# Expert weights split into fp32r parts for gate and up, with new buffers, a new load order and x1 kept in DRAM

### What is the reference?

```python
D_MODEL, SEQ, N_EXPERTS, TOP_K_IN_GROUP, D_EXPERT, MOE_BLOCK = 1024, 2048, 32, 2, 512, 128

def expert_block(args):
    xb, e = args
    a = xb @ w_gate[e]
    u = xb @ w_up[e]
    return (jax.nn.silu(a) * u) @ w_down[e]

out = lax.map(expert_block, (buf.reshape(n_blocks, MOE_BLOCK, D), block_e))
y_sorted = out.reshape(P, D)[dest] * w_sorted[:, None].astype(h.dtype)
y = jax.ops.segment_sum(y_sorted, tok_sorted, num_segments=T)
...
x = x + gt_a * rms_norm(mixed, g_post_attn[l])
h = rms_norm(x, g_pre_ffn[l]) * (1.0 + sc_f) + sh_f
y = hierarchical_moe(h, w_group[l], b_group[l], w_router[l], b_router[l], w_gate[l], w_up[l], w_down[l])
x = x + gt_f * rms_norm(y, g_post_ffn[l])
```

### What was edited?

Gate and up weights are loaded raw into one buffer each. VectorE splits them, half a piece at a time, into a high part in fp32r and the rest; TensorE forms high x high, high x low and low x high, three fp32r matmuls for each fp32 matmul before. The block's rows are split likewise, their rest formed in PSUM by a product with minus the identity (`x_rest`). The down products stay in plain fp32 and read a single raw buffer. SP reloads gate and up of the next expert ahead of down of the present one. The copies out of PSUM go to ScalarE, the product of gate and up to GpSimd, and the gather is issued ahead of the scatter of the block before. x1 is stored to DRAM in merge and loaded again in combine.

```diff
@@ load_expert -> load_piece @@
-def load_expert(eng, a, t, e, slot, free=lambda name: None):
-    for name, at, rows, cols in (("w_gate", W_GATE, KT, F), ("w_up", W_UP, KT, F), ("w_down", W_DOWN, FT, D)):
-        free(name)
-        eng.dma_start(t.weights[:, slot, at:at + rows * cols].rearrange("p (k n) -> p k n", n=cols), ...
+PIECES = ("w_gate", "w_up", "w_down")
+SPLIT = PIECES[:2]
+PIECE = KT * F
+CHUNKS = 2
+CHUNK = PIECE // CHUNKS
+def load_piece(eng, a, t, e, name):
+    rows = D if name != "w_down" else F
+    eng.dma_start(t.raw[name][:, :].rearrange("p (k n) -> p k n", k=rows // P),
+                  a[name][0, bass.ds(e, 1)].rearrange("a (p k) n -> p (a k) n", p=P)).then_inc(t.s_raw[name], 16)
@@ merge, SP: x1 of each 128 rows goes to DRAM @@
+                def store(i, b):
+                    sp.wait_ge(s["x1_steps"], 2 * i + 2)
+                    sp.dma_start(t.x1[bass.ds(i * P, P), :], x1_[b][:, :]).then_inc(s_x1[b], 16)
                     sp.wait_ge(s["h2_steps"], 2 * i + 2)
                     sp.dma_start(t.h2[bass.ds(i * P, P), :], h2[:, :]).then_inc(s["h2_stored"], 16)
@@ route, SP @@
-                for e in range(2):
-                    load_expert(sp, a, t, e, e)
+                for name in PIECES:
+                    load_piece(sp, a, t, 0, name)
@@ experts, SP @@
-                with sp.Fori(1, EXPERTS // 2) as pair:
-                    for b in range(2):
-                        e = pair * 2 + b
-                        prev = sp.value_load(t.cum_prev[0:1, bass.ds(e, 1)], min_val=0, max_val=MAX_BLOCKS)
-                        load_expert(sp, a, t, e, b, lambda name: sp.wait_ge(s[reader[name]], prev))
+                def reload(e, name):
+                    sp.wait_ge(s_split[name], e * CHUNKS)
+                    load_piece(sp, a, t, e, name)
+                def reload_down(e):
+                    ended = sp.value_load(t.cum_blocks[0:1, bass.ds(e, 1)], min_val=1, max_val=MAX_BLOCKS)
+                    sp.wait_ge(s["down_product"], ended)
+                    load_piece(sp, a, t, e, "w_down")
+                reload(1, "w_gate")
+                reload(1, "w_up")
+                with sp.Fori(1, EXPERTS - 1) as e:
+                    reload(e + 1, "w_gate")
+                    reload(e + 1, "w_up")
+                    reload_down(e)
+                reload_down(EXPERTS - 1)
@@ experts, GpSimd @@
+                def multiply(g):
+                    pool.wait_ge(s["gate_activated"], g + 1)
+                    pool.wait_ge(s["up_copied"], g + 1)
+                    pool.wait_ge(s["hidden_turned"], g)
+                    pool.tensor_tensor(hid[:, :], gate[:, :], up_sb[:, :], ALU.mult).then_inc(s["hidden"], 1)
...
-                with pool.Fori(0, total) as g:
-                    fetch(g + 2)
-                    (store of block g)
+                with pool.Fori(1, total) as g:
+                    multiply(g)
+                    fetch(g + 2)
+                    send(g - 1)
@@ experts, TensorE @@
+                def x_rest(g):
+                    for h in range(2):
+                        pe.wait_ge(s["x_hi"], 2 * g + h + 1)
+                        pe.matmul(xtp[h][:, :], minus[:, :], xT_hi[:, h * TPB:(h + 1) * TPB, :].rearrange("p b n -> p (b n)"),
+                                  start=False, stop=True, skip_group_check=True).then_inc(s["x_rest"], 1)
+                def products(bank, name, xs, cols, lo, n, ready):
+                    steps = PIECE // cols
+                    hi, lo_ = w_hi[name], w_lo[name]
+                    for k in range(steps):
+                        if ready is not None and k % (steps // CHUNKS) == 0:
+                            pe.wait_ge(s_split[name], ready[k // (steps // CHUNKS)])
+                        at = slice(k * cols + lo, k * cols + lo + n)
+                        pe.matmul(bank[:, :], xs[0][:, k, :], hi[:, at], start=(k == 0), stop=False)
+                        pe.matmul(bank[:, :], xs[0][:, k, :], lo_[:, at], start=False, stop=False)
+                        mm = pe.matmul(bank[:, :], xs[1][:, k, :], hi[:, at], start=False, stop=(k == steps - 1))
+                    return mm
...
-                    gate_product(g, slot, loads)
+                    ready = ready_for(g)
+                    loads = down_ready(g - 1)
                     turn_hidden(g - 1)
-                    up_product(g, slot, loads)
+                    gate_product(g, ready)
+                    up_product(g, ready)
                     turn(g + 1)
-                    down_product(g - 1, last, last_loads)
+                    down_product(g - 1, 0, loads)
+                    x_rest(g + 1)
+                    down_product(g - 1, 1, loads)
@@ experts, ScalarE (takes over the copies that VectorE had) @@
+                    copy_hidden(g - 1)
                     activate(g)
-                    copy_x(g + 1)
+                    copy_up(g)
+                    split_x(g + 1)
                     copy_y(g - 1)
@@ experts, VectorE (now splits weights only) @@
+                def split_piece(e, name, blocks=None):
+                    dve.wait_ge(t.s_raw[name], e * 16 + 16)
+                    if blocks is not None:
+                        dve.wait_ge(s[reader[name]], blocks)
+                    for c in range(CHUNKS):
+                        at = slice(c * CHUNK, (c + 1) * CHUNK)
+                        dve.tensor_copy(w_hi[name][:, at], t.raw[name][:, at]).then_inc(s_hi[name], 1)
+                        dve.wait_ge(s_hi[name], e * CHUNKS + (c + 1))
+                        dve.tensor_tensor(w_lo[name][:, at], t.raw[name][:, at], w_hi[name][:, at].bitcast(F32), ALU.subtract
+                                          ).then_inc(s_split[name], 1)
...
+                with dve.Fori(1, EXPERTS) as e:
+                    ended = blocks_upto(e)
+                    for name in SPLIT:
+                        split_piece(e, name, ended)
@@ combine: x1 comes back from DRAM @@
+                for i in range(NB):
+                    sp.dma_start(x1[i][:, :], t.x1[i * P:(i + 1) * P, :]).then_inc(s_x1[i], 16)
...
+                    if i + NB < TB:
+                        sp.dma_start(x1[i % NB][:, :], t.x1[(i + NB) * P:(i + NB + 1) * P, :]).then_inc(s_x1[i % NB], 16)
...
-                    dve.tensor_tensor(res[i % NR][:, :], res[i % NR][:, :], t.x1[:, i, :], ALU.add).then_inc(s_out, 1)
+                    dve.wait_ge(s_x1[i % NB], 16 * (i // NB + 1))
+                    dve.tensor_tensor(res[i % NR][:, :], res[i % NR][:, :], x1[i % NB][:, :], ALU.add).then_inc(s_out, 1)
```

More of the change, by code:

```diff
@@ L1046, in merge @@
         h2 = p.sb("h2", [P, D])
+        x1_ = [p.sb(f"x1_{i}", [P, D]) for i in range(2)]
         h2T = p.sb("h2T", [P, KT, P])
@@ L1061, in merge @@
         s_raw = [p.sem(f"m_w_out_loaded{i}") for i in range(RAW)]
+        s_x1 = [p.sem(f"m_x1_stored{i}") for i in range(2)]
         AHEAD = 2
@@ L1118, in _ @@
                     load_mixed(i)
-                with sp.Fori(0, TB - 1 - AHEAD) as i:
-                    load_mixed(i + (AHEAD + 1))
-                    load_x(i + 1)
+                def store(i, b):
+                    sp.wait_ge(s["x1_steps"], 2 * i + 2)
+                    sp.dma_start(t.x1[bass.ds(i * P, P), :], x1_[b][:, :]).then_inc(s_x1[b], 16)
                     sp.wait_ge(s["h2_steps"], 2 * i + 2)
                     sp.dma_start(t.h2[bass.ds(i * P, P), :], h2[:, :]).then_inc(s["h2_stored"], 16)
-                for i in range(TB - 1 - AHEAD, TB):
+                LAST = TB - 1 - AHEAD
+                with sp.Fori(0, LAST // 2) as pair:
+                    for b in range(2):
+                        i = pair * 2 + b
+                        load_mixed(i + (AHEAD + 1))
+                        load_x(i + 1)
+                        store(i, b)
+                for i in range(LAST // 2 * 2, TB):
+                    if i < LAST:
+                        load_mixed(i + (AHEAD + 1))
                     if i + 1 < TB:
                         load_x(i + 1)
-                    sp.wait_ge(s["h2_steps"], 2 * i + 2)
-                    sp.dma_start(t.h2[i * P:(i + 1) * P, :], h2[:, :]).then_inc(s["h2_stored"], 16)
+                    store(i, i % 2)
                 sp.wait_ge(s["h2_stored"], 16 * TB)
+                for b in range(2):
+                    sp.wait_ge(s_x1[b], 16 * TB // 2)
             @block.tensor
@@ L1273, in step @@
                     dve.wait_ge(s["reciprocals"], 2 * i + 1)
+                    if not isinstance(i, int) or i >= 2:
+                        dve.wait_ge(s_x1[b], (i - b) * 8)
+                        dve.wait_ge(s["x1_squares"], i - 1)
                     dve.scalar_tensor_tensor(out=x1, in0=o[:, :], scalar=rr[:, 0:1], in1=t.row["gate_attn"][:, :],
@@ L1325, in route @@
         gap, egap, dsum = (tile(n, TB) for n in ("gap", "egap", "dsum"))
-        E1, E2, off, rank = (row[:, h * TB * E:(h + 1) * TB * E].rearrange("p (t e) -> p t e", e=E)
```

(166 more changed lines are left out.)

32 lines of the change are left out of this document (8 added, 24 removed).

### What does the profiler show before the change?

The page is one execution under the profiler, slowest core; times in us unless marked ns, Lnnn a source line. Parts: engine busy times, 40 slices in busy tenths (PEclk is TensorE's granted clock), DMA queues, the critical chain, the costliest instruction groups (busy, mean ns, idle before and its releaser), DMA issues. The chain is left out here.

```text
span 3347.6 us, 43156 instructions
## 1 busy us (share of the span) xinstructions
PE 2919.6 (87%) x13535; PEld 2036.5 (61%) x13537; DVE 1212.5 (36%) x2830; ACT 914.6 (27%) x1637; POOL 209.7 (6%) x299
## 2 busy tenths in 40 slices
PE   5779999996999999999978994898989798899990
PEld 2457778884777789889867873443444344444440
DVE  2433231111897866756644555000000000000007
ACT  2321121111666654444443430000001000011104
POOL 0011110000000000000000000010101010011011
PEclk9989999997999999999989995998999899999995
DMA  8412223325333322322023324556564555644527
GB/s 293 170 64 97 92 88 107 105 100 158 90 100 93 84 71 85 85 76 81 25 72 112 111 84 175 227 202 249 200 236 179 227 227 234 238 161 177 199 83 301
DMA packets 128817, 481.78 MB, mean 144 GB/s; under 512 B 18236, under 2 KB 34652, under 8 KB 115104
## 3 DMA queue, kind: packets, MB, share of 16 engines
q1 hardware_dynamic: 105392, 389.57, 33.1%
q0 software_dynamic: 21168, 81.96, 6.7%
q10 hardware_dynamic: 2112, 8.39, 0.6%
HBM read 388.03 MB, written 91.83 MB: 143 GB/s over the span
## 5 line engine op out<-in xcount | busy, mean ns | idle before, releaser
L421 PE MATMUL prj_acc<-h_hi,prj_w_hi 128*128 128x512 f32 x800 | 329.4, 412 | 40.6 <-DVE prj_w_lo L598 30.3
L1614 PE MATMUL ex_yp<-ex_weights,ex_hidT 128*128 x752 | 358.0, 632 | 1.7 <-DVE ex_hidT L1683 1.7
L1590 PE MATMUL ex_gp<-ex_weights,ex_xT 128*128 x752 | 333.1, 596 | 1.8 <-ACT ex_xT L1648 1.8
L1597 PE MATMUL ex_up<-ex_weights,ex_xT 128*128 x752 | 330.5, 592 | 0.0
L421 PE MATMUL prj_acc<-h_hi,prj_w_lo 128*128 128x512 f32 x800 | 313.7, 392 | 0.0
L421 PE MATMUL prj_acc<-h_lo,prj_w_hi 128*128 128x512 f32 x800 | 313.2, 391 | 0.0
L880 PEld LDWEIGHTS fox_value<-unit_v,fox_probT 128*128 128x128 f32 x2176 | 271.7, 193 | 16.3 <-ACT fox_probT L910 6.1
L880 PE MATMUL fox_value<-unit_v,fox_probT 128*128 128x64 f32 x2176 | 276.8, 271 | 3.0 <-ACT fox_probT L910 2.6
L1614 PEld LDWEIGHTS ex_yp<-ex_weights,ex_hidT 128*128 128x128 f32 x752 | 150.9, 207 | 176.7 <-issue 176.7
L1590 PEld LDWEIGHTS ex_gp<-ex_weights,ex_xT 128*128 128x128 f32 x752 | 143.7, 191 | 182.9 <-issue 182.9
L1597 PEld LDWEIGHTS ex_up<-ex_weights,ex_xT 128*128 128x128 f32 x752 | 139.8, 191 | 157.8 <-issue 157.8
(11 more groups left out here) (260 smaller groups left out, 4186.1 us busy)
## 6 DMA issues: line engine op xcount, KB each, us to landing
ex_weights<-in_w_gate SPq DMA_DIRECT2D x32, 2048.0 KB, 12.8
ex_weights<-in_w_up SPq DMA_DIRECT2D x32, 2048.0 KB, 18.2
ex_weights<-in_w_down SPq DMA_DIRECT2D x32, 2048.0 KB, 8.8
mod_w_ada<-in_w_ada SPq DMA_DIRECT2D x12, 2048.0 KB, 7.8
prj_w_raw<-in_w_in POOLq DMA_DIRECT2D x24, 512.0 KB, 4.6
unit_q_hi<-q_hi_d SPq DMA_DIRECT2D x32, 384.0 KB, 4.7
unit_q_lo<-q_lo_d SPq DMA_DIRECT2D x32, 384.0 KB, 5.1
mod_xs<-in_x ACTq DMA_DIRECT2D x4, 2048.0 KB, 11.8
```

Of the source, the lines that this page charges most:

```text
L421: mm = pe.matmul(bank, a_[:, k, :], b_[:, k, rhs_cols], start=(k == 0 and a_ is w_hi[w] and b_ is h_hi), stop=(k == KT - 1 and a_ is w_lo[w]))
L1590: mm = pe.matmul(gp[:, :], xT[:, k, :], weight(slot, W_GATE, F, k, 0, F), start=(k == 0), stop=(k == KT - 1))
L1597: mm = pe.matmul(up[:, :], xT[:, k, :], weight(slot, W_UP, F, k, 0, F), start=(k == 0), stop=(k == KT - 1))
L1614: mm = pe.matmul(yp[h][:, :], hidT[:, k, :], weight(slot, W_DOWN, D, k, h * BANK, BANK), start=(k == 0), stop=(k == FT - 1))
```

### How fast was the old version?

| | before |
|---|---|
| median of 3 runs | 3348.29 us (3347.53 to 3348.93) |
| profiled execution | 3349.52 us, span 3347.6 us |
| mean granted TensorE clock | 0.938 |
| busy share of the span | PE 87%, PEld 61%, DVE 36%, ACT 27%, POOL 6% |
| HBM read and written | 388.03 MB and 91.83 MB, 143 GB/s over the span |
| TensorE busy in the gate, up and down groups | 333.1, 330.5 and 358.0 us |

### Faster or slower?

The kernel now needs 6.4% less time.

The kernel after takes 3135.16 us (3132.75 to 3136.37, 4 runs), the kernel before 3348.37 us (3347.53 to 3348.93, 4 runs) on the same chip: ratio 0.9363, 95% interval 0.9346 to 0.9379. That is 213 us less; the forecast was 128 us less, and the time lies near the low end of the range.

The account below looks back on a forecast made before the run. With starvation mostly gone, weight loads were to bound one-block experts and TensorE the other blocks: 17 x 27 + 30 x 19.5 = 1044 us, 150 gained, less about 12 and 5, net about -130: 3220 us, 8 in 10 between 3130 and 3310.

Parts of the forecast that it names:

- its sum: Whole kernel: expert stage 1044 us, 150 us gained; final stage adds about 12, start and x1 stores 5; net about -130.
- the passes: TensorE, gate and up: 48 fp32r passes per block at 0.23 us, 11.0 instead of 14.1 us; undisturbed block about 19.5 us.
- the gather: Expert stage: issued after the turn and a GpSimd multiply, it has some 18 instead of 14 us; its wait mostly goes.
- The starvation: Expert stage before: a starved block waits 5.8 us for the gather, takes 28.8 instead of 22.0; some 160 us in all.
- weight loads as the next bound: Expert stage: 7.3 MB per expert, slices seldom above 250 GB/s, so a one-block expert costs 25 to 29 us.
- the splits: VectorE, expert stage: 1.2 us per 1024 columns, about 19 us per expert, which just fit.
- combine: Final stage, VectorE busy 59.72 of 68 us: loading 8.4 MB of x1 adds about 12 us.
- Start and x1 stores: Outside the expert and final stages: the start and storing x1 cost some 5 us.
- The way to the other side: Expert changes: single-buffered down loads and splits in series lengthen each past 36 us; whole about 3400 us; slower given 0.08.

### Why was the prediction right, and where its sum was not?

**The main cause.** The 213 us come from two things in the expert stage, which went from 1180.7 to 950.4 us; reading x1 back took 16 us of the gain. In the kernel before, TensorE was starved at 16 of 47 blocks, for 5.2 to 6.0 us each, and for less at six more: the gather of its next rows was issued after the down products, right behind 6 MB of weight loads that left within 2 us. In one such block it landed 16.1 us later and was needed after 10.4. The starvation cost 140 us: the kernel before with its gather alone issued earlier took 3212 instead of 3351 us, its expert stage 1040.9 instead of 1180.7 us. About 94 us of that were the waits themselves; most of the rest was slower work after each. In that block, after 5.77 us of idle time, the granted clock was 0.50 (1.2 GHz) over the eight turns, which took 1.97 instead of 1.05 us, and 0.70 over the first 4 us of the down products; in the starved blocks these took 7.6 to 9.2 instead of 7.03 us. The other thing is the cheaper passes. With gate and up put back to plain fp32 products in the new kernel, the stage took 1067.6 us, 117 us more. Net of all that comes with them in the stage they are worth 90 us: the stage takes 1040.9 us with the gather alone issued earlier, 950.4 in the new kernel. The two passes per block that form the rest of x, about 0.45 us, take back 21 us of the 117.

**The two are tied.** The new kernel with the gather put back behind the scatter took 3314 us: all the rest of the change with a late gather is worth some 1%. A shorter block leaves a late gather less time (7.9 us in one block), and the waits after the first block rose from 94 to 143 us.

**In range, but not by its sum.** The forecast was 3220 us with a range down to 3130; 3135 lies 5 us inside it. The sum gave the expert stage 150 us of gain where 230 were measured, because it put in a bound, the loads of weights, that did not come. That the time fell inside the range is owed to its width, and so in part to luck.

**Right: the passes.** The forecast had 11.0 us per block for gate and up and a block of 19.5 us; the trace has 11.0 and 19.62.

**Right: the gather.** It said the earlier issue leaves some 18 us and the waits mostly go. In one block of the new kernel it leaves 16.5 us (issued at 2274.93, turned at 2291.4), the gather lands in 6.5 us (median), and no block after the first waits. The time left before the change had been put at 14 us; it was 10.4. The starvation had been put at 160 us, with 28.8 us for a starved block; it cost 140 us. The 28.8 us end before the slower down products that follow a wait; starved blocks behind one another took 29.7 to 31.1.

**Wrong: weight loads as the next bound.** The forecast read 250 GB/s off slices of the stage as if it were a ceiling, and charged 25 to 29 us to each expert of one block, 1044 us for the stage. The stage took 950.4 us. The slices showed what a stalled kernel asked for, averaged over bursts and pauses. The trace of the kernel before has 420 GB/s, with the DMA engines 99% busy, over 7.4 us in which weights and gather are under way, and the new kernel reaches 409 GB/s over a slice of 24.5 us. Experts of one block follow each other at 19.62 us in the new kernel (down loads at 2260.71 and 2280.33) and at 21.97 us in the fp32 kernel with the early gather. The Trainium skill's page "DMA: Bandwidth & Descriptors", section "Specifications", gives 435 GB/s as the fabric's ceiling. The 420 GB/s lie within 4% of it, so the trace agrees.

**Mis-sized: the splits.** The forecast took 1.2 us per 1024 columns for cast and subtraction alike, 19 us per expert. A cast of 2048 columns takes 1.22 us and a subtraction 2.29, 14.0 us per expert. Even so they held TensorE up at six changes of expert: these blocks are 15.5 us longer in all, 9.0 of them waits for the splits.

**Nearly right: combine.** Reading x1 back was put at 12 us; the stretch from the last down product to the end grew from 90.1 to 106.0 us. Start and x1 stores were put at 5 us; the first turn came 2 us earlier.

**The way to the other side** was single buffers and splits in series stretching each change of expert. It did not come, but it is real: with SP loading down first, then gate and up, the new kernel took 3472 us, slower than before, and TensorE waited 302.7 us for the split of gate.

### What carries over to other kernels?

Read a DMA limit from the busiest stretch with work outstanding, not from the mean of a stage that stalls: the mean says what was asked for. When a small gather starves an engine, look at what leaves just ahead of it; issuing it earlier, or spacing the loads, can be worth more than cheaper arithmetic (140 us here, against 90 us net). Cheaper arithmetic also shortens the time in which late data must land, so a fix of the order belongs with it.

### What did the runs show of the hardware?

VectorE's cast from float32 to fp32r ran at nearly twice the columns per us of its subtraction (1.22 against 2.29 us for 2048). Beside such work GpSimd took longer in the rows below, and so did one of the casts. GpSimd's and VectorE's timelines of the kernel after:

```profile
2292.34 2.02 POOL L1572 TENSOR_TENSOR ex_hid<-ex_gate,ex_up_sb 128x512 f32<-128x512 f32 x1 [9.72 <-ACT ex_up_sb L1720]
2296.30 2.73 POOL L1565 DMA_INDIRECT ex_xg<-h_d,ex_ids_now  x1 [0.81 <-POOL ex_ids_now L1562]
...
2311.96 1.26 POOL L1572 TENSOR_TENSOR ex_hid<-ex_gate,ex_up_sb 128x512 f32<-128x512 f32 x1 [8.78 <-ACT ex_up_sb L1720]
2314.17 1.02 POOL L1565 DMA_INDIRECT ex_xg<-h_d,ex_ids_now  x1 [0.81 <-POOL ex_ids_now L1562]
...
2290.94 2.29 DVE L1757 TENSOR_TENSOR ex_w_gate_lo<-ex_w_gate_raw,ex_w_gate_hi 128x2048 fp32r<-128x2048 f32 x1
2293.15 2.29 DVE L1755 CAST ex_w_up_hi<-ex_w_up_raw 128x2048 fp32r<-128x2048 f32 x1
2295.48 2.29 DVE L1757 TENSOR_TENSOR ex_w_up_lo<-ex_w_up_raw,ex_w_up_hi 128x2048 fp32r<-128x2048 f32 x1
2297.69 1.22 DVE L1755 CAST ex_w_up_hi<-ex_w_up_raw 128x2048 fp32r<-128x2048 f32 x1
```

With VectorE at work the product took 2.02 instead of 1.26 us, the issue of the gather 2.73 instead of 1.02, and the cast that met the product 2.29 instead of 1.22. The Trainium skill's page "SBUF — State Buffer", section "Who interferes with whom", says that GpSimd shares a port pair with VectorE, which whoever issues first holds for the whole instruction where VectorE runs in a 2-port mode, and that a VectorE instruction with two inputs in SBUF contends with a GpSimd instruction that reads SBUF. The product and the cast agree: the product began under a subtraction that ran to about 2293.2 and ended some 1.2 us after it, about its length alone, and the cast that began under the product ended some 1.1 us after the product. No gather came late for it: this one had 14.7 us until its turn (2296.30 to 2311.02). Whether the splits lost time by it is not shown.
